# VectorE sums a raw weight block straight from SBUF, without ScalarE's copy in PSUM

## The edit

ScalarE's copy of a21 is left out. VectorE waits for the transfer itself and reads a21 in `d_raw`, beside a22 for the first sum and beside a11 for the third, all in SBUF. The second and the fourth sum still read one operand in PSUM; all four are still written to PSUM.

```diff
@@ ScalarE
-            def copy_a21(u):
-
-                act.wait_ge(a1_in, 16 * (u.index + 1))
-                if u.at:
-                    act.wait_ge(sum_lo, (u.index - 1) * 4 + 2)
-                else:
-                    act.wait_ge(x_new, KT * layer + KT - 1)
-                act.activation(copied(u, 0), d_raw[:, 1, 0:u.cols], ACT.Copy).then_inc(a21_copied, 1)
...
                 if t == OUT_TILES - 2:
-                    copy_a21(first)
                     d_high(first, 0)
...
                 d_high(u, 5)
-                if nxt is not None:
-                    copy_a21(nxt)
@@ VectorE
                 a11, a21, a12, a22 = copy_room(u)
                 if s == 0:
-                    dve.wait_ge(a21_copied, u.index + 1)
+                    dve.wait_ge(a1_in, 16 * (u.index + 1))
                     dve.wait_ge(a22_in[u.index % 2], 16 * (u.index // 2 + 1))
                     dve.tensor_tensor(copied(u, 1), a21, a22, ALU.add).then_inc(sums_made, 1)
...
             def copy_room(u):
-                return d_raw[:, 0, 0:u.cols], copied(u, 0), d_raw[:, 2, 0:u.cols], d_raw[:, 3 + u.index % 2, 0:u.cols]
+                return d_raw[:, 0, 0:u.cols], d_raw[:, 1, 0:u.cols], d_raw[:, 2, 0:u.cols], d_raw[:, 3 + u.index % 2, 0:u.cols]
```

More of the change, by code:

```diff
@@ L276, in build @@
     a22_in = [sem(f"a22_in{i}") for i in range(2)]
-    a21_copied = sem("a21_copied")
     sums_made = sem("sums_made")
```

## The program it belongs to

```python
def finish_layer(x, o_mix, qm, mk, mv, w_out, g_ffn, w_gate_up, w_down):
    ...
    x = x + o @ w_out
    gate, up = jnp.split(rmsnorm(x, g_ffn) @ w_gate_up, 2, axis=-1)
    return x + (jax.nn.silu(gate) * up) @ w_down
```

## Where the time went without the edit

| what | value |
|---|---|
| time, median of 3 runs | 1434.32 us (1434.19 to 1434.83) |
| the profiled execution | 1433.91 us, its span 1432.1 us |
| TensorE matmul busy | 1349.7 us, 94% of the span |
| VectorE busy | 999.9 us, 70% |
| ScalarE busy | 819.8 us, 57% |
| GpSimd busy | 614.6 us, 43% |
| chain that ended last | TensorE 77%, VectorE 9%, ScalarE 7%, GpSimd 3% |

### One profiled run, no edit

The page is one execution under the profiler, slowest core; times in us unless marked ns, Lnnn a source line. Parts: engine busy times, 40 slices in busy tenths (PEclk is TensorE's granted clock), DMA queues, the critical chain, the costliest instruction groups (busy, mean ns, idle before and its releaser), DMA issues.

```text
span 1432.1 us, 26748 instructions
## 1 busy us (share of the span) xinstructions
PE 1349.7 (94%) x9724; PEld 1261.5 (88%) x9724; DVE 999.9 (70%) x1932; ACT 819.8 (57%) x1689; POOL 614.6 (43%) x450
## 2 busy tenths in 40 slices
PE   6899999998999999999789999998899999999996
PEld 5778888788999999999787888877899999999985
DVE  7665556457888887788646666665678888778865
ACT  5454444556655664666435777785466566546643
POOL 2512122144754763566441222212556367536642
PEclk9999999999999999999889999999999999999999
DMA  7224333121233323223211222220222322332222
GB/s 269 77 83 129 116 116 119 47 96 53 89 89 103 97 90 96 90 96 92 79 59 60 84 93 76 88 72 30 81 89 78 108 89 93 94 102 97 89 84 72
DMA packets 62467, 131.16 MB, mean 92 GB/s; under 512 B 6237, under 2 KB 14429, under 8 KB 62209
## 3 DMA queue, kind: packets, MB, share of 16 engines
q1 hardware_dynamic: 57680, 121.23, 26.3%
q10 hardware_dynamic: 4656, 8.21, 1.6%
HBM read 118.85 MB, written 10.57 MB: 90 GB/s over the span
## 4 chain that ended last, share of the span: by engine, by line
PE 77%; DVE 9%; ACT 7%; issue 3%; POOL 3%; DVEq 1%; DMA 0%; ACTq 0%; POOLq 0%; SPq 0%
PE score L1135 28%; PE acc L818 18%; PE out_ps L1135 14%; PE turned L1135 7%; PE turned L925 3%; PE out_ps L954 2%; PE score L887 1%; PE score L902 1%; ACT w_hi L1161 1%; POOL sumsq L698 1%; DVE work_b L1658 1%; POOL d_lo L742 1%; DVE x_lo L1779 1%; DVE work_c L1628 1%; POOL w_lo L689 1%
## 5 line engine op out<-in xcount | busy, mean ns | idle before, releaser
L742 POOL TENSOR_TENSOR d_lo<-d_raw,d_hi 128x512 fp32r<-128x512 f32 (+1 forms) x204 | 257.4, 1265 | 217.7 <-ACT d_hi L1367 217.4
L689 POOL TENSOR_TENSOR w_lo<-w_raw,w_hi 128x1024 fp32r<-128x1024 f32 x54 | 132.9, 2462 | 344.6 <-ACT w_hi L1161 344.3
L1367 ACT ACTIVATE d_hi<-acc 128x512 fp32r<-128x512 f32 (+1 forms) x272 | 158.6, 583 | 106.1 <-PE score L1135 73.4
L1135 PE MATMUL score<-x_hi,d_hi 128*128 128x288 f32 x704 | 209.2, 297 | 7.6 <-POOL d_lo L742 3.7
L1135 PE MATMUL score<-x_lo,d_hi 128*128 128x288 f32 x704 | 207.7, 295 | 0.0
L1806 DVE TENSOR_TENSOR d_lo<-acc,d_hi 128x512 fp32r<-128x512 f32 (+1 forms) x272 | 182.3, 670 | 35.7 <-ACT d_hi L1367 31.3
L1135 PE MATMUL score<-x_hi,d_lo 128*128 128x288 f32 x704 | 207.0, 294 | 0.0
L1367 ACT ACTIVATE d_hi<-d_raw 128x512 fp32r<-128x512 f32 (+1 forms) x204 | 125.8, 619 | 111.4 <-PE out_ps L1135 67.7
L818 PE MATMUL acc<-xg_hi,w_hi 128*128 128x288 f32 x640 | 150.1, 316 | 0.8 <-POOL w_lo L689 0.8
L1135 PEld LDWEIGHTS score<-x_hi,d_hi 128*128 128x128 f32 x704 | 131.9, 187 | 9.8 <-POOL d_lo L742 4.6
L818 PE MATMUL acc<-xg_hi,w_lo 128*128 128x288 f32 x640 | 137.4, 296 | 0.0
(11 more groups left out here) (233 smaller groups left out, 3757.8 us busy)
## 6 DMA issues: line engine op xcount, KB each, us to landing
d_raw<-in_w_gu SPq DMA_DIRECT2D x44, 512.0 KB, 3.7
d_raw<-in_w_gu SPq DMA_DIRECT2D x88, 256.0 KB, 2.7
w_raw<-in_w_in SPq DMA_DIRECT2D x40, 512.0 KB, 3.3
w_raw<-in_w_out SPq DMA_DIRECT2D x16, 512.0 KB, 3.3
d_raw<-in_w_dn SPq DMA_DIRECT2D x32, 256.0 KB, 2.7
d_raw<-in_w_dn SPq DMA_DIRECT2D x16, 512.0 KB, 3.8
out_k_o<-kb ACTq DMA_DIRECT2D x12, 288.0 KB, 2.2
out_v_o<-vf_z ACTq DMA_DIRECT2D x12, 288.0 KB, 2.6
```

What stands on the lines that cost most here:

```text
L689: pool.tensor_tensor(w_lo(s, par)[:, 0:cols], raw(s, par, cols), w_hi(s, par)[:, 0:cols].bitcast(F32), ALU.subtract).then_inc(wlo_made, 1)
L742: pool.tensor_tensor(d_lo[:, n % RING, 0:u.cols], weight(u, r), d_hi[:, n % RING, 0:u.cols].bitcast(F32), ALU.subtract).then_inc(plain_lo, 1)
L1135: mm = pe.matmul(bank, w, a[:, f, k, :], start=(k == 0 and i == 0 and r in (0, 1, 3)), stop=(k == u.kts - 1 and i == 2), skip_group_check= ...
L1367: act.activation(d_hi[:, n % RING, 0:u.cols], weight(u, r), ACT.Copy).then_inc(dhi_made, 1)
```

## On the chip

Change in run time: +0.55%.

The kernel after takes 1442.35 us (median of 8 runs, 1436.82 to 1446.02) against 1434.26 us for the kernel before in the same rounds: a ratio of 1.0055, 95% interval 1.0033 to 1.0076. It is slower, by about 8 us. The profiled execution is one of the quicker ones: 1436.82 us, span 1435.0 us. The times scatter over 9 us where those of before scatter over 3.5 us, and they follow the granted clock of TensorE: its mean is 0.989 in the two quickest runs, of 1436.8 and 1436.9 us, and 0.978 to 0.982 in the three slowest, of 1445.3 to 1446.0 us.

A forecast was written before the change was run, and what follows sets the result against it. TensorE was taken to set the pace in the feed-forward stretches, so only late operands count. Steady units losing 3 to 6 us and layer starts 2 to 4 us made about 7 us: 1441 us, range 1434.5 to 1452.

The forecast's parts named there:

- the two engines take turns: VectorE sums with both operands in SBUF and GpSimd exclude each other; a 288-column subtraction takes 0.45 us alone, 0.87 us beside GpSimd.
- the removed copy buys almost nothing: In steady units, dropping ScalarE's 0.60 us copy in 68 units gains almost nothing, since VectorE was not waiting for it.
- 3 to 6 us, from 0.2 to 0.4 us in each of some 16 steady units: In odd gate units, sums and GpSimd's work taking turns lose 0.2 to 0.4 us each in some 16 units, 3 to 6 us.
- the deadline: In an odd gate unit, the second half of GpSimd's pair ends near 498.2 us; TensorE wants it by about 498.1 us.
- 2 to 4 us at the two layer starts, from taking turns: At each layer start, three sums beside GpSimd's two subtractions delay the first product by 1 to 2 us, 2 to 4 together.

## Review

### Why the prediction came true, and where its sum was wrong

The forecast was a loss of about 7 us, 1441 us, made of turn-taking between VectorE and GpSimd. Measured were 1442.35 us, a ratio of 1.0055. The main cause is the one named, but nearly all the loss that the trace shows from it lies in two places, the starts of the feed-forward part of the two layers: there the first sum waits for GpSimd and takes 1.78 us instead of 0.69 us, and TensorE, kept waiting longer, then runs at a lower granted clock. In the profiled execution the starts lose 3.2 and 2.8 us. With ScalarE's copy put back in the first unit of each layer, and the other 66 units reading SBUF, the kernel took 0.9999 of the time before. The turn-taking was forecast rightly; that the sum came out near the measured time is luck, as the terms below show.

**That the two engines take turns: right.** It was read from one subtraction in the old trace, 0.45 us with GpSimd idle and 0.87 us beside it. The Trainium skill says so in SBUF — State Buffer, section Who interferes with whom: a VectorE instruction with two SBUF inputs contends with a GpSimd instruction that reads SBUF, and the second one waits. The trace agrees: 1.78 us beside GpSimd, and 0.69 us when GpSimd's two subtractions were held until the sums were made, with both operands in SBUF all the same. In that form the whole kernel took 1.0009 of the time before.

**That the removed copy buys almost nothing: right.** With 66 of 68 copies gone and the two layer starts left alone, the ratio is 0.9999 (0.9991 to 1.0008).

**3 to 6 us, from 0.2 to 0.4 us in each of some 16 steady units: wrong, it is nothing.** These are the odd gate units, in which GpSimd is busy right ahead of the first sum. The contention comes as foreseen: the first sum takes 1.18 us in the unit shown, and GpSimd makes its three low parts in one run of 4.38 us. But nothing is late for TensorE: the steady units of the first layer take 342.55 us before and 342.56 us after, those of the second 354.75 and 354.74 us. The failed step is the deadline. The forecast had the second of GpSimd's low parts end near 498.2 us for a product that wants it at 498.1 us. That was 1.1 us later than in the kernel before (497.12 us): 0.4 us for the first sum and the full 0.69 us of the third. In the kernel after, where TensorE reaches this unit 2.61 us later, the second low part ended at 500.25 us, which is 497.64 us in the forecast's time: 0.5 us later than before, and in time. The three low parts took 1.42, 1.74 and 1.30 us, against 1.29 to 1.30 us each before, so the two sums held them up by less than their own length.

**2 to 4 us at the two layer starts, from taking turns: the right place, too small, and for only half of the reason.** Two sums that take 1.1 and 0.4 us longer delay the path there by about 1.3 us at each start, within the 1 to 2 us that were forecast. Not in the sum was the granted clock: the next twelve matmuls took 3.22 us instead of 1.82 us and the two behind them 0.97 us instead of 0.50 us, at 0.66 over the ten microseconds around them instead of 1.00. That makes 3.2 us out of 1.3 us at the first start. A kernel with the old copies and 1.6 us of needless work on VectorE at each start shows that a delay without contention costs too, a ratio of 1.0024, and that the clock decides how much: its runs with a mean granted clock of 0.991 took 1433.6 to 1436.5 us, those with 0.985 took 1440.4 to 1441.2 us. The two wrong terms, one too large and one too small, nearly cancel.

**What stays open.** SBUF reads in the first units alone gave ratios of 1.0020 and 1.0033, the whole change 1.0055 and 1.0054. So the starts are needed for the loss, but alone they gave only a third to three fifths of it. In one profiled execution of the whole change the end of the second layer ran at a granted clock of 0.83 and took 4.4 us more than before; in another it ran at 1.00 and took 0.25 us more. How often the clock falls there, and whether the change makes it fall oftener, is not settled.

### What to carry to other kernels

Before VectorE gets a second operand from SBUF, look for what GpSimd does at that moment: the instruction's own duration will not show the price in a quiet spot (0.69 us), only beside GpSimd (1.78 us). In a steady stretch with slack, waits of half a microsecond in 16 units and smaller ones in others cost nothing here, while waits of 1.1 and 0.4 us in each of two units at the start of a stage did cost. A delay where TensorE already pauses can cost more than itself, since the clock may fall: here 1.3 us became 3.2 us, and 1.6 us of needless work became 3.5 us at one start and 1.7 us at the other.

### What the runs showed of the hardware

A wait of VectorE for GpSimd stands inside the duration of VectorE's instruction, not as idle time before it: the same sum shows 0.69 us or 1.78 us. At the start of the first layer's units the granted clock fell behind a pause of TensorE of 1.8 us, where in the kernel before it stayed at 1.00 through pauses of up to 1.4 us. Near the end of the kernel before, TensorE pauses twice for 2.4 to 2.5 us: behind the first pause the clock was 0.52 over three microseconds (1390 to 1393 us), behind the second 1.00 (1405 to 1408 us). So the length of one pause did not decide it. Which matmuls ran at the lower clock differed between the two layer starts of one execution of the kernel with a delay alone (3.22 and 1.82 us for the same twelve).
